# Attention finish in three places of a step, alternating units, last rows scaled on VectorE

**Profiler page.** The page is one execution under the profiler, slowest core; times in us unless marked ns, Lnnn a source line. Parts: engine busy times, 40 slices in busy tenths (PEclk is TensorE's granted clock), DMA queues, the critical chain, the costliest instruction groups (busy, mean ns, idle before and its releaser), DMA issues.

```text
span 2596.4 us, 37267 instructions; the slowest of 8 cores (2564.1 to 2596.4 us)
## 1 busy us (share of the span) xinstructions
PE 2472.4 (95%) x14487; PEld 1397.7 (54%) x14630; DVE 1259.5 (49%) x1953; ACT 410.6 (16%) x739; POOL 59.6 (2%) x110
## 2 busy tenths in 40 slices
PE   6889999999999999999999999988888899999997
PEld 3445555555555555555555555545444466665443
DVE  4768666444544455443336332677777511115214
ACT  2110000000000000001011001444444300001012
POOL 0000000000000000000000000111110000000000
PEclk8999999999999999999999999999999999999999
DMA  7753444444444444420344443999971344448966
GB/s 173 175 133 108 153 140 142 136 145 147 144 151 153 153 153 144 135 82 16 129 130 128 126 124 86 168 148 138 127 141 33 113 140 142 157 140 245 344 212 212
DMA packets 126652, 374.17 MB, mean 144 GB/s; under 512 B 13568, under 2 KB 19072, under 8 KB 126336
## 3 DMA queue, kind: packets, MB, share of 16 engines
q1 hardware_dynamic: 106976, 311.18, 38.8%
q0 software_dynamic: 17184, 56.25, 14.0%
q10 hardware_dynamic: 2304, 4.20, 0.4%
HBM read 402.59 MB, written 58.79 MB: 178 GB/s over the span
## 4 chain that ended last, share of the span: by engine, by line
PE 89%; DVE 4%; ACT 3%; issue 3%; DMA 1%; ACTq 0%; DVEq 0%; POOLq 0%; POOL 0%; SPq 0%
PE ps L678 33%; PE ps L1166 12%; PE ps L918 9%; PE ps L1353 7%; PE ps L620 6%; PE ps L898 5%; PE ps L977 4%; PE ps L794 3%; PE ps L1250 2%; PE ps L997 1%; PE ps L987 1%; PE ps L1068 1%; PE ps L1067 1%; PE ps L600 1%; ACT rl_a L1088 1%
## 5 line engine op out<-in xcount | busy, mean ns | idle before, releaser
L678 PE MATMUL ps<-XG_a,ws_a 128*128 128x360 bf16 (+2 forms) x4940 | 865.0, 337 | 2.7
L678 PEld LDWEIGHTS ps<-XG_a,ws_a 128*128 128x128 bf16 x4992 | 488.5, 98 | 379.0
L449 DVE TENSOR_TENSOR ws_a<-stg_a,g_in_a 128x1024 bf16<-128x1024 f32 x304 | 358.3, 1220 | 166.4 <-DMA stg_a<-w_in_t 166.3
L918 PE MATMUL ps<-XG_a,ws_a 128*128 128x360 bf16 (+1 forms) x1521 | 266.4, 337 | 1.4 <-DVE zt_a L936 0.6
L918 PEld LDWEIGHTS ps<-XG_a,ws_a 128*128 128x128 bf16 x1536 | 150.2, 98 | 117.1 <-issue 0.7
L620 PE MATMUL ps<-XG_a,uw_a 128*128 128x360 bf16 (+1 forms) x944 | 177.6, 349 | 18.8 <-DVE Pz_a L523 7.7
L1166 PE MATMUL ps<-YA_a,WO_a 128*128 128x360 bf16 x1024 | 160.2, 317 | 0.0
L1166 PE MATMUL ps<-G_a,WO_a 128*128 128x360 bf16 x1024 | 159.3, 316 | 0.0
L620 PEld LDWEIGHTS ps<-XG_a,uw_a 128*128 128x128 bf16 x960 | 96.3, 101 | 99.4 <-issue 29.7
L977 PE MATMUL ps<-CQG_a,WQ_a 128*128 128x360 bf16 (+1 forms) x765 | 144.3, 337 | 0.7
L898 PE MATMUL ps<-XG_a,ws_a 128*128 128x360 bf16 (+1 forms) x767 | 137.0, 337 | 0.4
(11 more groups left out here) (158 smaller groups left out, 2051.7 us busy)
## 6 DMA issues: line engine op xcount, KB each, us to landing
stg_a<-w_in_t SPq DMA_DIRECT2D x304, 512.0 KB, 5.0
WO_a<-wbf SPq DMA_DIRECT2D x128, 512.0 KB, 4.4
wbf<-w_out_t POOLq DMA_DIRECT2D x64, 512.0 KB, 18.9
ust_a<-w_in_t SPq DMA_DIRECT2D x36, 512.0 KB, 5.2
XA_a<-x_own SPq DMA_DIRECT2D x32, 360.0 KB, 4.2
outA<-HA_a SPq DMA_DIRECT2D x32, 360.0 KB, 11.2
XG_a<-x_own POOLq DMA_DIRECT2D x15, 616.0 KB, 8.9
wst_a<-w_ckv SPq DMA_DIRECT2D x16, 576.0 KB, 5.0
```

The costliest lines, as they stand in the source:

```text
L449: tt(WS[i % 2][:, 8 * c:8 * c + 8, :], stg[q % 3][:, :, :], gains(8, 8 * c, 128), ALU.mult)
L678: mm(o, w[:, kc, :], XG[:, kc, c0:c1], kc == 0, kc == 31)
L918: mm(o, w[:, kc, :], xk(kc, g), kc == 0, kc == 31)
```

**Old kernel.**

- time, median of 3 runs (lowest to highest): 2633.36 us (2598.59 to 2702.06)
- the profiled execution: time, span of its slowest core: 2598.04 us, 2596.4 us
- PE busy, of the span: 2472.4 us (95%)
- PEld busy: 1397.7 us (54%)
- DVE busy: 1259.5 us (49%)
- ACT busy: 410.6 us (16%)
- chain that ended last, by engine: PE 89%, DVE 4%, ACT 3%, issue 3%, DMA 1%
- L977 (q units), PE busy, count: 144.3 us, 765

**Reference program.**

```python
xn = rmsnorm(x, g_in)
gB, gC, h, z_conv, c_q, c_kv, k_rope, z_attn = jnp.split(xn @ w_in, PROJ_SPLITS, axis=-1)
y_conv = gB * causal_short_conv(gC * h, conv_w) * jax.nn.silu(z_conv)       # 2048 wide
q = (rmsnorm(c_q, q_norm_g) @ w_uq)        # 16 heads x (128 + 64 rotary)
kv = (rmsnorm(c_kv, kv_norm_g) @ w_ukv)    # 16 heads x (128 key + 128 value)
attn = chunk_causal_attention(q_full, k_full, v)   # mask by chunks of 64, softmax, float32 sums
y = concatenate([y_conv, attn * jax.nn.silu(z_attn)], axis=-1)
out = rmsnorm(x + y @ w_out, g_final)
```

**Patch.** The seven pieces of a finish each get one of three places in a step: 0, right after the exp; 1, after the flush that follows; 2, where all were before. The units of the next head are dealt in an order in which q units alternate with k and v units. The weight by which a step gets more units has a new term, larger in blocks of few steps and after wide blocks. In the last block's store all row tiles but the last are scaled on VectorE alone; the last has three of eight pieces on ScalarE instead of four.

```diff
--- before.py
+++ after.py
@@ -1010,6 +1010,11 @@
         return [lambda g=g, part=part: unit_q(h, g, part) for g in range(NG) for part in range(2)] + \
             [lambda c0=c0: unit_k(h, c0) for c0 in range(0, eP, 512)]
 
+    def blend(a, b):
+        both = sorted([((2 * i + 1) / (2 * len(a)), 0, i) for i in range(len(a))] +
+                      [((2 * i + 1) / (2 * len(b)), 1, i) for i in range(len(b))])
+        return [(a, b)[w][i] for _, w, i in both]
+
     def v_units(p):
         return [lambda t0=t0: unit_v(p, t0) for t0 in range(0, eT, 2)]
 
@@ -1043,7 +1048,9 @@
         nx = per[(i + 1) % SP_]
         pv = per[i - 1]
         ops = 1 if all(t[1] == 0 for t in x[1]) else 2
-        need_.append(0.84 * width(x) + 200 * ops + 200 * (ops - 1) - (2 * width(nx) + width(pv)) / 2.4)
+        own = sum(1 for q in per if q[0] == x[0])
+        chain = 1200 + 5.2 * blocks[x[0] - 1]
+        need_.append(0.84 * width(x) + 200 * ops + 200 * (ops - 1) - (2 * width(nx) + width(pv)) / 2.4 + chain / min(own, 7))
     rank = sorted(range(SP_), key=lambda i: -need_[i])
 
     def deal(us):
@@ -1179,11 +1186,16 @@
         c = sum(1 for q in per if q[0] == per[(x + 1) % SP_][0])
         return (range(7) if c > 6 else (0, 0, 1, 2, 2, 3, 4) if c > 4 else (0, 0, 1, 2, 2, 3, 3) if c > 3 else (0, 0, 0, 1, 1, 2, 2))
 
+    def settle(x, pos):
+        while slow and (slow[0][0] < x or slow[0][0] == x and slow[0][2] <= pos):
+            slow.pop(0)[1]()
+
     NS = len(steps)
     WCE = max(1, int(NS * 0.85) // 64)
     nwc = [0]
     qk(0)
     behind, slow = [], []
+    POS = (2, 2, 2, 1, 1, 0, 0)
     todo = []
     gb = -1
     for x in range(NS):
@@ -1200,7 +1212,7 @@
                     vu = v_units(pr)
                     half = (len(vu) + 1) // 2
                     us += vu[:half] if h % 2 == 0 else vu[half:]
-                todo = deal(us)
+                todo = deal(blend(us[:2 * NG], us[2 * NG:]))
         if first:
             gb += 1
         if x + 1 < NS:
@@ -1214,7 +1226,9 @@
         else:
             for p_, (j, off, m1) in enumerate(ti):
                 act(pt[:, p_, off:w], psum[:, sp + p_, off:w], AF.Exp, scale=ATTN_SCALE)
+        settle(x, 0)
         flush()
+        settle(x, 1)
         for u_ in todo[i]:
             if evq:
                 flush()
@@ -1244,8 +1258,7 @@
                 ms(pt[64:128, p_, off:m1], 0.0)
         while behind:
             behind.pop(0)()
-        while slow and slow[0][0] <= x:
-            slow.pop(0)[1]()
+        settle(x, 2)
         for p_, (j, off, m1) in enumerate(ti):
             mm(psum[:, 4 + gb % 2, off:w], VH[(h // 2) % 2][:, j, (h % 2) * 128:(h % 2) * 128 + 128],
                pt[:, p_, off:w], first and p_ == 0, last and p_ == len(ti) - 1)
@@ -1272,7 +1285,7 @@
         behind.append(add_up)
         if last:
             behind.append(lambda h=h, g=g, gb=gb, x=x: slow.extend(
-                zip([x + 1 + q for q in spread(x)], finish_block(h, g, gb))))
+                zip([x + 1 + q for q in spread(x)], finish_block(h, g, gb), POS)))
         if i == SP_ - 1:
             flush()
             load_wq(h + 3)
@@ -1384,17 +1397,17 @@
         stt(h_, h_, gfin[:, dt:dt + 1], rA[:, :], ALU.mult, ALU.mult)
         dma("sp", D_["outA"][:, dt * nA:(dt + 1) * nA], h_, [h_], [])
 
-    def out_b(t_, fast):
+    def out_b(t_, last):
         r_ = fst[t_][:, 10:11]
         for c in range(8):
             h_ = HB[c][:, t_, :]
             o_ = D_["outB"][t_ * 128:(t_ + 1) * 128, c * 512:(c + 1) * 512]
-            if c % 2 == 0:
+            if last and c in (1, 4, 7):
+                act(h_, h_, AF.Copy, scale=r_)
+                dma("act", o_, h_, [h_], [])
+            else:
                 ts(h_, h_, r_, ALU.mult)
                 dma("sp", o_, h_, [h_], [])
-            else:
-                act(h_, h_, AF.Copy, scale=r_)
-                dma("act", o_, h_, [h_], [])
 
     outs = list(range(32))
     for j in range(min(NXR - 2, 4)):
```

**Estimate beforehand.** Cores 0 and 4 set the time, with TensorE the bound in core 4's attention: 2596.4 - 17.6 - 12 - 3 gives about 2564 us, below core 7, so about 2570 us of span and 2574 us predicted, range 2562 to 2612 us.

**After the run.** Run time stayed within half a per cent, down by 0.17%.

The changed kernel took 2593.9 us (median of 20 runs) against 2598.99 us before (median of 20 in the same comparison): the ratio of the undisturbed runs is 0.9983, with a 95% interval of 0.9975 to 0.9991. It is faster by 0.17%, a fifth of what was forecast. The profiled execution took 2591.57 us, its span is 2590.0 us. In some executions of any kernel here the cores of one die show a lower granted clock and the time is longer (two of the three runs in the table before were such); the ratios leave them out.

A forecast was written before the change was run, and what follows sets the result against it.

The forecast's parts named there:

- The 15.0 us in front of the sums: TensorE's wait before a block's sums in core 4's attention; 15.0 us, called doubtful as VectorE gets less time, counted as kept.
- way to the other side: Each of a core's 48 sums waits 1.5 us longer for VectorE, 72 us against some 33 gained; time near 2640 us.
- The waits for ScalarE's copies of k and v: TensorE's 25.1 us of waits for KH and VH on core 4; alternating units with VectorE's saves about half, 12 us.
- The wait for the output bank: 16 TensorE waits in core 4's attention, 17.6 us, should go nearly whole as a finish's last step moves ahead of units.
- The tail: At core 4's end ScalarE squares the last add 2.3 us late; scaling earlier rows on VectorE saves some 3 us.
- The ceiling: Core 7, at 2573.5 us with another share of rows, gains only the tail, so about 2570 us of span remains.

**Why the prediction was wrong.**

The forecast was 2574 us, from 33 us saved on core 4; measured was 2593.9 us, a ratio of 0.9983, and 7 us on core 4 (2596.4 to 2589.4 us in the profiled runs).

The main cause: the matmuls with ones that form a block's sums now stand directly behind the next step's scores, before VectorE has added and split the sums, so TensorE waits there. Its waits at these matmuls rose from 17.8 to 37.1 us on core 4, and from start to start from some 17 to 47 us, which gives back most of what the change saves elsewhere. With the chain ahead of the sums shortened to one VectorE operation these waits were 9.5 us, core 4's span was 2570.7 us instead of 2589.4 us, and the kernel took 2579.75 us, 0.9925 of the time before (0.9905 to 0.9945); it does not compute the same sums.

The step that failed is "The 15.0 us in front of the sums is the doubtful one ... I count it as kept": the forecast put the sums' loss of the unit ahead of them at nothing, and it cost some 30 us. The two waits are not even the same one. Before, the sums waited for the copy of q out of the bank that they take (on core 0 the view names it, 11.0 us; core 4's 15.0 us are the same by their times). Those waits went with the change, and waits of 37.1 us for VectorE's addition and two halves came in their place. The forecast had this as its way to the other side: 48 sums with 1.5 us each, 72 us. That mechanism is what happened, at well under half the price (47 us from start to start are 1.0 us a sum, and 17 us went). A doubtful term was given its best value, zero, when its own bound was larger than the whole gain.

- The waits for ScalarE's copies of k and v: forecast to lose 12 of 25 us by alternating the units, as two units in a row were taken for the cause. They went whole, 27.0 us to none, but alternation did not do it. With the three places alone and the old order they are also gone; with alternation and the new dealing alone they are 32.9 us, and the kernel is 0.48% slower (of that loss most is, by an estimate, the granted clock, 0.97 in attention against 0.99). It is the sums ahead of the unit that do it: with the sums behind, the next unit falls on the bank of the unit just run, and its copy waits behind ln, exp and the exp of the scores.
- The wait for the output bank: forecast to go, 17.6 us. The wait listed fell to 5.8 us; counted from start to start, the V products behind a unit lost 15 us instead of 20. The multiplications were issued earlier, but their input comes from the late sums: counted from the start of VectorE's addition, ln began 3.2 us later instead of 3.7, and the last multiplication 5.9 instead of 7.2 (means of the 48 finishes of core 4).
- The tail: forecast 3 us. ScalarE was freed as forecast, yet the new store of the last rows alone measured 0.9998 (0.9989 to 1.0008). The chain of waits ran over ScalarE, but the kernel ends with its stores: behind TensorE's last matmul their data ended 2 us sooner than before (10 us instead of 12, at 390 GB/s), and the span did not (14.2 us instead of 13.9). Why is open.
- The ceiling was read rightly: the cores with other shares stood at 2563 to 2577 us, and when core 4 fell to 2570.7 us with the shorter chain, core 3 with 2577.6 us became the last. The changed kernel never came so far.

Not tried: the sums ahead of the unit and one step later for the same chain.

**What to carry to other kernels.**

Moving a piece of an in-order stream earlier takes away the work that hid its inputs: list what each moved piece waits for at its new place, and price that wait as its own term, not as "kept". Where two kinds of work share two banks in turn, ask whose copy stands between two uses of a bank; here 27 us of waits went when one pair of matmuls moved ahead of the units in that rotation. Moving that pair back behind the units, with ln and exp, while the two multiplications that need their result stayed ahead, cost 63 us of span on core 4: an in-order engine that waits for a moved piece holds up all that is issued behind it. The order of the units by itself brought nothing good. In the tail, follow the chain past the compute engines to the last store and to the end of the span before a gain is counted.

**What the runs showed of the hardware that was not expected.**

After a stop of about 2 us the granted clock of TensorE fell to its lower level. With the sums back behind the units, core 4 stood 2.07 us, and then (busy us and count of TensorE's matmuls, granted clock, DMA share, GB/s; and the timeline):

```profile
1818.00:1820.00 2.00, 0.12 (x1) 1.00 1.08 215
1820.00:1822.00 2.00, 1.81 (x7) 0.62 1.03 207
1822.00:1824.00 2.00, 2.00 (x12) 0.53 1.09 219
1824.00:1826.00 2.00, 1.70 (x11) 1.00 1.16 195
```

```profile
1820.19 2.32 PE L977 MATMUL ps<-CQG_a,WQ_a 128*128 128x360 bf16 x8 [2.07 <-ACT KH_a L988]
```

The eight matmuls of this q unit took 2.32 us, against 1.38 us for the same eight at the full 2.4 GHz: a granted clock of 0.62 and 0.53 in the two stretches after the stop is for the most part the lower level, 1.2 GHz. Not every such stop was followed by a fall: behind one of 1.86 us at 1807.64 us the granted clock stayed at 1.00.

Over the whole of core 4's attention the granted clock was 0.95 in that kernel (475.3 us), 0.97 in the one with the new order and dealing alone (432.0 us), and 0.99 in the kernel before and in the changed one. An estimate from these shares: the clock cost at most 24, 13 and 4 us. So up to some 20 of the 61 us by which attention was longer with the sums behind the units than in the changed kernel, and up to some 9 of the 12 us by which the new order and dealing alone lengthened it, are the clock and not the waits themselves.
